# A 512-wide moving operand for the gate and value products of a feed-forward block

## What was changed

The high and low columns now lie side by side in one tensor `HT`, and one matmul moves both (512 wide) past the high weights; the low weights still meet the high columns alone (256 wide). A bank then holds one gate or one value tile: its left half the products with the high columns, its right half those of the high weights with the low columns. ScalarE copies the right half to SBUF (`SU`, in the tensor `TMP`), VectorE adds the left half, and the taps read `SU` in place of PSUM. Gate tiles always use banks 6 and 7, value tiles 4 and 5. Some DMA semaphores are merged to make room for two new ones (`d_pool` for the pooling constants, `d_late` for `iota` and the last norm's weights; each user waits for both loads).

```diff
-        HTH, HTL = sb("HTH", 8, S, dt=F32R), sb("HTL", 8, S, dt=F32R)
+        HT = sb("HT", 2, 8, S, dt=F32R)
+        HTH, HTL = HT[:, 0], HT[:, 1]
...
+        SU = [TMP[:, f, :].rearrange("p (h s) -> p h s", h=2) for f in range(2)]
+        UPB = (6, 4)
...  scalar
+            def low_sum(half, f):
+                e.activation(SU[f][:, half, :], bank[UPB[half] + f][:, 256:512], ACT.Copy).then_inc(a_upb, 1)
+
             for g in range(NG + 1):
                 if g < NG:
                     split(PI["gate", g] + 2)
+                    e.wait_ge(p_used, PI["gate", g] + 1)
+                    for f in range(2):
+                        if g:
+                            e.wait_ge(v_upg, 2 * g - 1 + f)
+                        low_sum(0, f)
                     split(PI["val", g] + 2)
                     for f in range(2):
-                        j, w, ub = 2 * g + f, (4 if g % 2 else 6) + f, UB[f]
-                        if j > 1:
-                            e.wait_ge(v_mxl, j - 1)
+                        j, ub = 2 * g + f, UB[f]
                         if f:
                             e.wait_ge(p_used, PI["val", g] + 1)
                         else:
                             e.wait_ge(p_ft0, FT0["up", g])
+                        if g:
+                            e.wait_ge(v_upt, j - 1)
+                        low_sum(1, f)
+                        if j > 1:
+                            e.wait_ge(v_mxl, j - 1)
                         for half in range(2):
                             c = 22 * half + j
-                            e.activation(ub[:, half, :], bank[w][:, half * 256:half * 256 + 256], ACT.Identity,
+                            e.wait_ge(v_ups, 4 * g + 2 * half + f + 1)
+                            e.activation(ub[:, half, :], SU[f][:, half, :], ACT.Identity,
                                          bias=ptcol("conv_b", c), scale=ptcol("conv_w", 88 + c)).then_inc(a_upi, 1)
...  vector
+            def both_sums(g, half, f):
+                e.wait_ge(a_upb, 4 * g + 2 * half + f + 1)
+                e.tensor_tensor(SU[f][:, half, :], bank[UPB[half] + f][:, 0:256], SU[f][:, half, :],
+                                ALU.add).then_inc(v_ups, 1)
+
             for g in range(NG + 1):
                 if g < NG:
                     split(PI["gate", g] + 2)
+                    for f in range(2):
+                        both_sums(g, 0, f)
                     split(PI["val", g] + 2)
                     for f in range(2):
...
                         def tap(k, sh, half):
                             return e.scalar_tensor_tensor(
-                                out=ub[:, half, sh:256], in0=bank[w][:, half * 256:half * 256 + 256 - sh],
+                                out=ub[:, half, sh:256], in0=SU[f][:, half, 0:256 - sh],
                                 scalar=ptcol("conv_w", 44 * k + 22 * half + j), in1=ub[:, half, sh:256],
                                 op0=ALU.mult, op1=ALU.add)
 
+                        both_sums(g, 1, f)
                         e.wait_ge(a_upi, 2 * j + 2)
...  tensor
+            def wide_tiles(i, half, g, cols=None):
+                wh, wl = piece(i, 8)
+                for f in range(2):
+                    b = bank[UPB[half] + f]
+                    if g:
+                        e.wait_ge(v_ups, 4 * g - 3 + 2 * half + f)
+                    for k in range(8):
+                        if f == 0:
+                            col_ready(cols, k)
+                        fs = slice(f * 128, (f + 1) * 128)
+                        if k == 7:
+                            e.matmul(b[:, 0:256], wl[:, k, fs], HTH[:, k, :], start=False, stop=False)
+                        p = e.matmul(b[:, :].rearrange("p (a s) -> p a s", a=2), wh[:, k, fs], HT[:, :, k, :],
+                                     start=k == 0, stop=k == 7)
+                        if k < 7:
+                            e.matmul(b[:, 0:256], wl[:, k, fs], HTH[:, k, :], start=False, stop=False)
+                    if f:
+                        p.then_inc(p_used, 1)
+                    elif half:
+                        p.then_inc(p_ft0, 1)
...
-                    ws = (4, 5) if g % 2 else (6, 7)
-                    feature_tiles(PI["gate", g], ws, 0,
-                                  ((v_upt, 2 * g - 3), (v_upt, 2 * g - 2)) if g > 1 else (), False,
-                                  cols=None if g else "ffn")
-                    feature_tiles(PI["val", g], ws, 256, (), True)
+                    wide_tiles(PI["gate", g], 0, g, cols=None if g else "ffn")
+                    wide_tiles(PI["val", g], 1, g)
```

More of the change, by code:

```diff
@@ L415, in build @@
         d_x = [sem(f"d_x{t}") for t in range(T)]
-        d_cn, d_cn2, d_pt, d_pos, d_br, d_pa, d_pw, d_gb, d_wsm, d_iota, d_wrt, d_gbf, d_out = (
-            sem("d_" + n) for n in ("cn", "cn2", "pt", "pos", "br", "pa", "pw", "gb", "wsm", "iota", "wrt", "gbf",
-                                    "out"))
+        d_cn, d_cn2, d_pt, d_pos, d_br, d_pool, d_gb, d_wsm, d_late, d_wrt, d_out = (
+            sem("d_" + n) for n in ("cn", "cn2", "pt", "pos", "br", "pool", "gb", "wsm", "late", "wrt", "out"))
         d_raw = [sem(f"d_raw{i}") for i in range(RAW)]
@@ L450, in build @@
         a_rh, v_rl, a_rsu = sem("a_rh"), sem("v_rl"), sem("a_rsu")
-        a_w0, v_w0 = sem("a_w0"), sem("v_w0")
+        a_w0, v_w0, a_upb, v_ups = (sem(n) for n in ("a_w0", "v_w0", "a_upb", "v_ups"))
         def sync(e):
@@ L477, in sync @@
             load_pieces(5, 7)
-            e.dma_start(pool_a, a["pool_a"]).then_inc(d_pa, 16)
-            e.dma_start(pool_w, a["pool_w"].rearrange("g c d -> c g d")).then_inc(d_pw, 16)
+            e.dma_start(pool_a, a["pool_a"]).then_inc(d_pool, 16)
+            e.dma_start(pool_w, a["pool_w"].rearrange("g c d -> c g d")).then_inc(d_pool, 16)
             load_pieces(7, 18)
@@ L489, in sync @@
             e.wait_ge(p_cols, COL["ml1", 1])
-            e.dma_start(iota, a["iota"].partition_broadcast(P)).then_inc(d_iota, 16)
-            e.dma_start(gbf, a["norm_f_w_2"].partition_broadcast(P)).then_inc(d_gbf, 16)
+            e.dma_start(iota, a["iota"].partition_broadcast(P)).then_inc(d_late, 16)
+            e.dma_start(gbf, a["norm_f_w_2"].partition_broadcast(P)).then_inc(d_late, 16)
             ex = {}
@@ L1728, in vector @@
                 e.reduce_sum(px, MM, AX).then_inc(own.up(), 1)
-            e.wait_ge(d_iota, 16)
+            e.wait_ge(d_late, 32)
             for half in range(2):
@@ L1946, in vector @@
             add_back(1, 0)
-            e.wait_ge(d_gbf, 16)
+            e.wait_ge(d_late, 32)
             e.wait_ge(g_rstd, RSTD["out", 0])
@@ L2183, in tensor @@
             e.wait_ge(a_pcp, 2)
-            e.wait_ge(d_pa, 16)
+            e.wait_ge(d_pool, 32)
             pool_mean(0)
@@ L2190, in tensor @@
             turn_probs(3)
-            e.wait_ge(d_pw, 16)
             pool_mix(0)
```

## The computation

```python
def causal_dwconv(u, w, bias):          # CONV_WIDTH = 3
    s = u.shape[1]
    upad = jnp.pad(u, ((0, 0), (CONV_WIDTH - 1, 0), (0, 0)))
    out = bias
    for j in range(CONV_WIDTH):
        out = out + w[j] * upad[:, j:j + s]
    return out
...
h = rmsnorm(x, norm_ffn_g[l])
u = causal_dwconv(h @ w_up[l], conv_w[l], conv_b[l])
gate, val = jnp.split(u, 2, axis=-1)
x = x + (jax.nn.silu(gate) * val) @ w_down[l]
```

## Where the time went without the edit

| | |
|---|---|
| Time, median of 3 runs | 1037.91 us (1037.17 to 1038.5) |
| Span of the profiled execution | 1036.3 us |
| PE (TensorE) busy | 1013.6 us, 98% |
| DVE (VectorE) busy | 843.3 us, 81% |
| ACT (ScalarE) busy | 664.5 us, 64% |
| L2013, L2014, L2015 with `HTH`/`HTL` moving, 256 wide | x576 each, mean 287, 283, 283 ns |
| the three products with 512 wide moving | mean 390 to 410 ns |
| L1073 DVE, the low part of a piece | x230, mean 2182 ns |
| L547 ACT, the high part of a piece | x231, mean 1823 ns |

### One profiled run, no edit

One profiled execution on the slowest core, in us unless ns is written; L12 is line 12 of the kernel. 1 busy time (PEld: TensorE's weight loads), 2 busy tenths in 40 slices (PEclk: granted clock), 3 DMA queues, 4 the chain that ended last, 5 costly groups with the idle time before them and its releaser, 6 DMA issues.

```text
span 1036.3 us, 14963 instructions
## 1 busy us (share of the span) xinstructions
PE 1013.6 (98%) x5574; PEld 864.5 (83%) x5574; DVE 843.3 (81%) x1091; ACT 664.5 (64%) x835; POOL 37.4 (4%) x43
## 2 busy tenths in 40 slices
PE   7999999999999999999999999999999999999997
PEld 6787999999999888999888878777877777777774
DVE  5855776676778877888769799999999999999977
ACT  5664655555465755676355777777777777777764
POOL 2000000000000111101020000000000000000000
PEclk9999999999999999999999999999999999999999
DMA  9734546464624454443105989898989898989871
GB/s 345 273 122 142 174 163 233 143 223 158 209 89 162 161 189 142 124 162 100 64 34 214 354 333 385 348 383 344 388 349 386 347 384 346 382 351 383 348 308 45
DMA packets 82711, 253.62 MB, mean 245 GB/s; under 512 B 4160, under 2 KB 42176, under 8 KB 62656
## 3 DMA queue, kind: packets, MB, share of 16 engines
q1 hardware_dynamic: 82624, 252.50, 65.2%
HBM read 251.44 MB, written 1.05 MB: 244 GB/s over the span
## 4 chain that ended last, share of the span: by engine, by line
PE 45%; DVE 2%; issue 2%; ACT 1%; POOLq 0%; POOL 0%; ACTq 0%; DVEq 0%
PE bank L2013 12%; PE bank L2015 12%; PE bank L2014 12%; PE bank L2538 4%; PE bank L2515 1%; PE bank L2559 1%; PE bank L2474 0%; PE bank L2483 0%; ACT MXH L929 0%; DVE MXL L1620 0%; PE bank L2590 0%; PE bank L2591 0%; ACT CV L924 0%; PE bank L2494 0%; ACT WH L547 0%
## 5 line engine op out<-in xcount | busy, mean ns | idle before, releaser
L1073 DVE TENSOR_TENSOR WL<-raw,WH 128x2048 fp32r<-128x2048 f32 x230 | 495.0, 2182 | 85.8 <-ACT WH L547 85.6
L547 ACT ACTIVATE WH<-raw 128x2048 fp32r<-128x2048 f32 x231 | 419.6, 1823 | 126.9 <-PE bank L2015 82.9
L2013 PE MATMUL bank<-WH,MXH 128*128 128x512 f32 x552 | 226.4, 410 | 0.2 <-DVE WL L1073 0.2
L2015 PE MATMUL bank<-WH,MXL 128*128 128x512 f32 x552 | 215.2, 390 | 0.0
L2014 PE MATMUL bank<-WL,MXH 128*128 128x512 f32 x552 | 215.1, 390 | 0.0
L2013 PE MATMUL bank<-HTH,WH 128*128 128x256 f32 x576 | 165.0, 287 | 1.2 <-DVE HTL L1096 1.2
L2014 PE MATMUL bank<-HTL,WH 128*128 128x256 f32 x576 | 163.0, 283 | 0.0
L2015 PE MATMUL bank<-HTH,WL 128*128 128x256 f32 x576 | 163.0, 283 | 0.0
L2013 PE MATMUL bank<-WH,HTH 128*128 128x512 f32 x348 | 139.3, 400 | 3.4 <-DVE WL L1120 1.9
L2014 PE MATMUL bank<-WL,HTH 128*128 128x512 f32 x348 | 135.6, 390 | 0.0
L2013 PEld LDWEIGHTS bank<-WH,MXH 128*128 128x128 f32 x552 | 103.8, 188 | 27.1 <-issue 7.1
(11 more groups left out here) (404 smaller groups left out, 1127.8 us busy)
## 6 DMA issues: line engine op xcount, KB each, us to landing
raw<-in_exp_w_up SPq DMA_DIRECT2D x52, 1024.0 KB, 8.0
raw<-in_exp_w_gate SPq DMA_DIRECT2D x52, 1024.0 KB, 8.2
raw<-in_exp_w_down SPq DMA_DIRECT2D x52, 1024.0 KB, 6.9
raw<-in_w_in SPq DMA_DIRECT2D x34, 1024.0 KB, 5.2
raw<-in_w_up SPq DMA_DIRECT2D x22, 1024.0 KB, 5.4
raw<-in_w_down SPq DMA_DIRECT2D x11, 1024.0 KB, 5.0
raw<-in_w_out SPq DMA_DIRECT2D x8, 1024.0 KB, 5.0
raw<-in_w_o SPq DMA_DIRECT2D x4, 1024.0 KB, 5.7
```

The lines of the kernel that those rows point to most:

```text
L547: e.activation(WH[i % HL][:, 0:n], raw[i % RAW][:, 0:n], ACT.Copy).then_inc(a_wh, 1)
L1073: e.tensor_tensor(l, r, h.bitcast(F32), ALU.subtract).then_inc(v_wl, 1)
L2013: e.matmul(out_, ah, bh, start=start, stop=False)
L2015: return e.matmul(out_, al, bh, start=False, stop=stop)
```

## Measured

Change in run time: +0.87%.

The changed kernel takes 1046.51 us (median of 4 runs, 1045.89 to 1047.35) where the kernel before took 1037.54 us in the same session: a ratio of 1.0087, 95% interval 1.0074 to 1.010, slower by about 9 us. The profiled executions span 1043.7 and 1036.3 us.

What follows compares the result with a forecast made beforehand. The prediction took the VectorE and ScalarE loop (17.25 us a group) to become the limit over TensorE's 16.5. About 2 us plus 1 us, against up to 2 us back, gave net about plus 1 us: 1039 us, between 1033 and 1046.

Steps and rivals of the forecast that it cites:

- TensorE saves about 0.5 us a group: Gate and value products: a wide and a narrow one take about 0.345 us, not 0.35 to 0.36; 32 sets save 0.5.
- The loop of VectorE and ScalarE grows from 15.0 to 17.25 us and becomes the limit: Serial per-group loop: four sums and low copies add 2.25 us to 15.0, passing TensorE's 16.5 us.
- 0.25 us times nine groups for the middle: Groups of gate and value tiles: each 0.25 us longer than 17.0 us, times nine, about 2 us more.
- 1 us at the last group: End of the last group: its second tile comes late, adding 1 us.
- Up to 2 us back because taps read SBUF: VectorE's taps: reading SBUF may make them a little shorter, up to 2 us less in all.

## Afterwards

### Why the prediction was wrong

The forecast was about 1 us more, 1039 us and at most 1046; measured were 1046.5 us, 9.0 us more (ratio 1.0087). For the steady groups the mechanism was right. The start of the stretch was priced at nothing, the end too low, and a credit for taps that read SBUF did not come.

**The main cause of the outcome.** The change puts four sums of VectorE, with low copies of ScalarE ahead of them, into the one serial loop of weight splits and tile chains that the two engines run for each group of 256 features, and that loop then feeds TensorE too late. With the 44 sums left out (and with them the product of high weights and low columns, which TensorE still forms but nothing reads) and all else kept, the kernel took 1036.2 us, 10.3 us less. With the wide product put back to two narrow ones and the sums kept, it took 1047.4 us: the wide operand is not what costs. About half of the loss arises at the start. With the sums left out in the first two of eleven groups only, the kernel took 1041.5 us, 5.0 us less (3.7 us less in the traced stretch, of 7.9 us that the change added there).

**TensorE saves about 0.5 us a group (right in kind, half the size).** The spacing of starts was the right measure: a set of three products took 0.36 us, a wide and a narrow one 0.352 instead of the forecast 0.345, so the saving is 0.24 us a group. The spacings that the forecast itself had read, 0.12 and 0.23 us, already add up to 0.35. It decided nothing, since TensorE was no longer the limit.

**The loop of VectorE and ScalarE grows from 15.0 to 17.25 us and becomes the limit (right).** The forecast took these 15.0 us from the 17.0 us of a group, less 2.0 us in which VectorE stood free ahead of the split of a gate piece, and added 2.25 us for sums and copies. In the steady groups the loop takes 17.19 us, the added parts are 2.28 us in the timelines, and the free time is gone.

**0.25 us times nine groups for the middle, and nothing of its own for the start (the step that failed).** Seven groups in the middle lost 1.5 us, so the steady difference had the right size. The step that failed is that it was taken for the early groups too, whose smaller slack was not read. Before its first down product TensorE goes through the gate and value products of two groups, 11.5 us for each instead of 17. VectorE and ScalarE needed 12.6 us from the first taps of one of these groups to those of the next (114.11 to 126.68 in the trace before), not much less than their later 15.0. So TensorE caught up with them, and this was in the trace before: the weight split for the value product of the third group was done at 137.1 us and needed at 138.25, 1.1 us of slack instead of 2. Two groups of added sums and copies made that split 4.1 us later. TensorE stood still for 3.5 us, and its granted clock then fell to 1.2 GHz, so that the value product took 7.1 us in place of 5.6. From the first to the second down product the changed kernel took 22.0 us against 17.0 before: 5.0 us.

**What the fall of the clock is worth.** With 16 idle products put into the long wait of the third group the clock stayed at 2.4 GHz and the kernel took 1045.4 us; in the trace 1.4 us came back on the spot and 0.7 us was left at the end, as VectorE's loop took the rest. The Trainium skill, "TensorE: Matmul & The Clock Gate", section "HAM oscillation — how this bites in real kernels", describes this pattern, a TensorE that waits for data (there for a DMA) and comes back at the lower clock; by that, the trace agrees: 0.50 of 2.4 GHz behind the wait, 1.00 where idle products filled it.

**1 us at the last group (too small).** From the start of the tenth down product to the first transpose of the next norm the change added 1.9 us, and VectorE's chain for the last tile ends 1.9 us later, counted from the same start. TensorE ends its last product 1.1 us later by that count; this is the delay that was foreseen. The other 0.8 us shows after the last product: VectorE goes from that chain, without free time, through a split, the additions to the residual and the next norm (10.2 us before and after), with nothing in between to take up the delay.

**Up to 2 us back because taps read SBUF (wrong).** The taps are VectorE's additions of the earlier two columns of the convolution. Four of them took 1.65 us from PSUM and 1.67 us from SBUF. ScalarE's scaled copies became slower, from 556 to 597 ns in the mean. The Trainium skill, "VectorE: DVE Perf Modes", section "The TRN2 errata — SBUF-src ops pay a fixed extra latency per instruction", gives ScalarE 224 fixed cycles from SBUF and 172 from PSUM, an estimate of 43 ns at its 1.2 GHz; the trace agrees with 41 ns. The same table gives VectorE 58 from SBUF and 120 from PSUM, which would have made each tap some 65 ns shorter (an estimate from that table; the section adds that 58 is too low, with about 150 measured for a copy). The taps here took 476 ns from PSUM and 481 ns from SBUF, so for them the measurement decides against the table.

**What stays open.** The stretch accounts for 7.9 us and the spans differ by 7.4, the medians by 9.0 with an interval of about 7.7 to 10.4 us; whether anything outside the stretch adds to it was not followed. The traced execution of the changed kernel was the shortest of its four (spans 1043.7, 1044.0, 1044.7 and 1045.2 us), and the two longest had the lowest mean granted clock (0.996 and 0.995 against 0.998). That mean also takes in the start and the end of the kernel. With idle products in the wait it was 0.998 or 0.999 in all executions. So the clock may cost more in some executions than in the one traced; no trace shows it.

### What to carry to other kernels

When two engines feed a third, as here, compare them in every phase and not in the steady one alone: look for the transfer of work with the least time between "ready" and "needed", count how many rounds of the added work come before it, and price that wait first. At the start of this loop a part of TensorE's work was missing, while the helpers' loop was almost complete. Saving instructions on TensorE, where the spacing of starts followed the columns streamed, bought little here (0.24 us a group). It was paid for with operations in a serial hand-over between two other engines, which lengthened their loop by 2.2 us a group, as much as the slack of 2.0 us and a little more.

### What the runs showed of the hardware

- A 128x128 product with 512 columns and one with 256, in turn, start 0.352 us apart per pair, and three of 256 columns 0.36 us: about 0.12 and 0.23 us each, nearly by columns alone, with a new weight load each time. The recorded durations (283 and 390 ns) overlap and don't add up.
- Idle fp32 products of 128 columns took 0.22 us each: 32 of them filled 7.1 us, 16 of them 3.6 us. The profile shows 64 instructions for the 32.
- After 3.5 us without a product the granted clock was 0.50 in the window from 142 to 144 us and in part of the windows on either side (0.76 and 0.89), and a pair took 0.64 us instead of 0.35.
- Waits of 0.2 to 0.7 us ahead of a value product left the granted clock at 1.00.
